# The output product of the first layer in two parts, its first four chunks inside the last stick-breaking unit

## The diff under test

Six of the eight panels of the output matrix (2 to 7) have their product made in two parts. The part over the input chunks 0 to 3 (the differential attention's output) stands in items 2 to 11 of the last stick-breaking unit, as twelve half products of 12 matmuls; VectorE adds each to `h`. The part over the chunks 4 to 7 stands behind the unit, after the panels 0 and 1, which are made whole. Two half panels arrive as one weight panel. The splits of `y` are spread over the items from item 10 of the unit before, in pieces of 1024 tokens (the last chunk in two of 512), the load of `x` into `h` starts three items earlier, the `ada` work is moved to other items, and the last item's value product stands behind the first piece of the output product.

```diff
--- before.py
+++ after.py
@@ -328,7 +328,7 @@
         def norm_out(n, k, h):
             return S("norm_out"), norm_at(NORM_OUT, n, (k, h))
 
-        SPLIT_PIECES = {"mix": 2 * KC, "y1": 2 * KC, "mem": KC, "x": 2 * KC, "y2": 2 * KC, "mlp": 2 * KC, "u2": 2 * KC, "y3": 10}
+        SPLIT_PIECES = {"mix": 2 * KC, "y1": KC + 1, "mem": KC, "x": 2 * KC, "y2": 2 * KC, "mlp": 2 * KC, "u2": 2 * KC, "y3": 10}
 
         def split_from(n):
 
@@ -380,7 +380,7 @@
             return lambda k, lo, hi: t[:, k, lo:hi]
 
 
-        def chunk_product(pe, g, b, x, h, width=T, ready=None, order=range(KC), free=None, inner=None):
+        def chunk_product(pe, g, b, x, h, width=T, ready=None, order=range(KC), free=None, inner=None, at=0):
 
             w = min(width, HALF)
             for k in order:
@@ -388,7 +388,7 @@
                     inner()
                 if ready is not None:
                     ready(k)
-                f, m = product(pe, b[:, :w], W(g, k), x(k, h * HALF, h * HALF + w), k == order[0], k == order[-1])
+                f, m = product(pe, b[:, :w], W(g, k + at), x(k, h * HALF, h * HALF + w), k == order[0], k == order[-1])
                 if k == order[0] and (h == 0 if free is None else free):
                     f.then_inc(S("weight_free"), 1)
             return m
@@ -477,6 +477,7 @@
 
 
 
+
         FIRST_CHUNKS = [("q", 0, 0), ("k", 0, 0), ("q", 0, 1), ("r", 0, 0), ("r", 0, 1), ("k", 0, 1), ("r", 0, 2), ("r", 0, 3),
                         ("v", 0, 0), ("v", 0, 1), ("t", 0, 0), ("t", 0, 1)]
 
@@ -491,10 +492,64 @@
             u, w = N_DA + j, N_DA + j + 1
             o = [("o", u - 1, 0), ("o", u - 1, 1)] if j == 0 and s == 2 else []
             if w == UNITS:
-                return [("ada", u, 0)] if s == 7 else []
+                return ([("ada", u, 0)] if s == 2 else []) + [("w",) + WO_HALVES[n] for n in WO_HALF_AT.get(s, ())]
             t = [("t", u, 1)] if j == 0 and s == 0 else []
+            if u == UNITS - 2 and s in (8, 11):
+                return [("ada", u, 0)] if s == 8 else []
             return t + o + {0: [("q", w, 0)], 1: [("q", w, 1)], 3: [("k", w, 0)], 4: [("k", w, 1)], 6: [("v", w, 0)], 7: [("v", w, 1)],
                             9: [("t", w, 0)], 10: [("t", w, 1)], 11: [("ada", u, 0)]}.get(s, [])
+
+
+
+        WO_HALVES = [(p, h) for p in range(2, KC) for h in range(2)]
+        WO_HALF_AT = {s: (s - 2,) if s < 10 else (2 * s - 12, 2 * s - 11) for s in range(2, 12)}
+        u_y1 = pair(in_u, in_y)
+
+
+        Y1 = [(k, 0, T) for k in range(KC - 1)] + [(KC - 1, h * HALF, (h + 1) * HALF) for h in range(2)]
+        Y1_AT = {(2, 10): 0, (2, 11): 1, (3, 0): 2, (3, 1): 3, (3, 3): 4, (3, 5): 5, (3, 7): 6, (3, 10): 7}
+
+        def y1_act(act, n):
+            k, lo, hi = Y1[n]
+            if n == 0:
+                act.wait_ge(S("proj_mm"), CHUNK["v", UNITS - 1, 1] + 1)
+            if k < N_DA:
+                act.wait_ge(S("da_y_ready"), k + 1)
+            elif n == KC - 1:
+                act.wait_ge(S("sb_acc"), SB_N * (k - N_DA) + SB_ITEMS.index((3, 0)) + 1)
+            else:
+                act.wait_ge(S("sb_acc"), SB_N * (k - N_DA + 1))
+            high(act, in_u(k, lo, hi), yT[:, k, lo:hi]).then_inc(S("split_high"), 1)
+
+        def y1_dve(dve, n):
+            k, lo, hi = Y1[n]
+            dve.wait_ge(S("split_high"), split_from("y1") + n + 1)
+            low(dve, in_y(k, lo, hi), yT[:, k, lo:hi], in_u(k, lo, hi)).then_inc(S("split_low"), 1)
+
+        def y1_ready(pe, h):
+            return lambda k: pe.wait_ge(*split_ready("y1", k + 1 + (h if k == KC - 1 else 0)))
+
+        def wo_half_dve(dve, c):
+            n, (what, p, h) = CHUNK[c], c
+            if n == CHUNK["w", 2, 0]:
+                dve.wait_ge(*chunk_done(("ada", UNITS - 1, 0)))
+                dve.wait_ge(S("x_in"), 80)
+                dve.wait_ge(S("x_late"), 128)
+            dve.wait_ge(S("proj_mm"), n + 1)
+            dst = hT[:, p, h * HALF:(h + 1) * HALF]
+            dve.tensor_tensor(dst, dst, bank(n % 2), ALU.add).then_inc(S("proj_evac"), 1)
+
+        def wo_pe(pe, q):
+
+            p, h = NATURAL[q]
+            a, x = divmod(p - 2, 2)
+            g = UNIT_MAIN + (3 + p if p < 2 else 5 + a)
+            first = h == 0 and (p < 2 or x == 0)
+            if first:
+                panel_in(pe, g)
+            pe.wait_ge(S("wo_evac"), q + 1)
+            chunk_product(pe, g, bank(q % 4), u_y1, h, ready=y1_ready(pe, h) if q < 2 else None, order=range(0 if p < 2 else 4, KC),
+                          free=first, at=0 if p < 2 else 4 * x - 4).then_inc(S("gemm_mm"), 1)
 
         SB_ITEMS = [(kb, half) for kb in range(4) for half in range(2)] + [(kb, 1) for kb in range(4, NT)]
         SB_N = len(SB_ITEMS)
@@ -540,6 +595,12 @@
             elif what == "o":
                 pe.wait_ge(S("osq_ready"), w + 1)
                 m = pe.matmul(b, cst("ones"), osq[:, h * HALF:(h + 1) * HALF], start=True, stop=True)
+            elif what == "w":
+                a, x = divmod(w - 2, 2)
+                if x == 0 and h == 0:
+                    panel_in(pe, UNIT_MAIN + a)
+                m = chunk_product(pe, UNIT_MAIN + a, b, u_y1, h, ready=y1_ready(pe, h) if w == 2 and h == 0 else None, order=range(4),
+                                  free=x == 0 and h == 0, at=4 * x)
             else:
                 g = 3 * w + UNIT_PANEL[what]
                 if h == 0:
@@ -555,6 +616,8 @@
 
         def chunk_act(act, c):
             n, (what, w, h) = CHUNK[c], c
+            if what == "w":
+                return
             act.wait_ge(S("proj_mm"), n + 1)
             b, cols = bank(n % 2), slice(h % 2 * HALF, (h % 2 + 1) * HALF)
             if what == "ada":
@@ -855,6 +918,8 @@
             if g < SB_ALL:
                 for c in sb_chunks(g // SB_N, g % SB_N):
                     chunk_act(act, c)
+                if divmod(g, SB_N) in Y1_AT:
+                    y1_act(act, Y1_AT[divmod(g, SB_N)])
 
         def sb_dve(dve, g):
             if g < SB_ALL:
@@ -894,9 +959,18 @@
                     da_final(dve, N_DA - 1)
                 if j == 0 and s == 2:
                     dve.wait_ge(S("av_ready"), DA_N)
-                at = (2, 3, 5) if j == 0 else (1, 3, 5)
-                if s in at:
-                    ada_dve(dve, N_DA + j, at.index(s))
+                at = {(j, s): (N_DA + j, x) for j in range(3) for x, s in enumerate((2, 3, 5) if j == 0 else (1, 3, 5))}
+                at.update({(2, 9): (UNITS - 1, 0), (2, 11): (UNITS - 1, 1), (3, 1): (UNITS - 1, 2)})
+                if (j, s) in at:
+                    ada_dve(dve, *at[j, s])
+                if (j, s) in Y1_AT:
+                    y1_dve(dve, Y1_AT[j, s])
+                for c in sb_chunks(j, s):
+                    if c[0] == "w":
+                        wo_half_dve(dve, c)
+                if g == SB_ALL - 1:
+                    dve.wait_ge(*chunk_done(("w", KC - 1, 1)))
+                    dve.sem_inc(S("wo_evac"), 2)
 
 
         ar = Arena()
@@ -2305,6 +2379,15 @@
                 sync.wait_ge(S("w_split"), m + CREDIT)
                 load_panel(2 * m, 0)
 
+            def load_wo(n):
+
+                at = 2 * UNIT_MAIN
+                if 3 <= n < 5:
+                    load_panel(at + n - 3, n % 2)
+                else:
+                    p, half = at + 2 + 2 * (n % 5), slice(n // 5 * HALF, (n // 5 + 1) * HALF)
+                    sync.dma_start(w_raw[:, n % 2, :].rearrange("p (o n) -> p o n", o=2), w_d[p:p + 2, :, half].rearrange("o p n -> p o n"))                        .then_inc(w_in[n % 2], 16)
+
             def load_ada(n):
                 if n > 0:
                     sync.wait_ge(S("ada_sum"), n)
@@ -2321,14 +2404,19 @@
             for u in range(UNITS):
                 for s in range(3):
                     load_main(3 * u + 3 + s) if u + 1 < UNITS else None
+                    if 3 * u + s == 3 * UNITS - 2:
+                        sync.wait_ge(S("w_split"), UNIT_MAIN + CREDIT)
+                        load_wo(0)
                     load_ada(3 * u + s)
-            load_main(UNIT_MAIN)
             sync.wait_ge(S("ada_sum"), 3 * UNITS)
-            load_panel(2 * UNIT_MAIN + 1, 1)
-            with loop(sync, LATER // 2 - 1) as i:
+            load_wo(1)
+            for n in range(2, KC):
+                sync.wait_ge(S("w_split"), n + (UNIT_MAIN + CREDIT - 1))
+                load_wo(n)
+            with loop(sync, LATER // 2 - 4) as i:
                 for x in range(2):
-                    sync.wait_ge(S("w_split"), 2 * i + (UNIT_MAIN + CREDIT + x + 1))
-                    load_panel(2 * i + (2 * UNIT_MAIN + 2 + x), x)
+                    sync.wait_ge(S("w_split"), 2 * i + (UNIT_MAIN + CREDIT + x + 7))
+                    load_panel(2 * i + (2 * UNIT_MAIN + 8 + x), x)
             for h in range(2):
                 for k in range(KC):
                     sync.wait_ge(S("final_dve"), KC * h + k + 1)
@@ -2384,11 +2472,8 @@
```

(23 more changed lines are left out.)

## The computation

```
ya = diff_attention(qa, ka, va, lam, g_subln[l], lam_init)
yb = stick_breaking_attention(qs, ksb, vs)
y = jnp.concatenate([ya, yb], axis=-1)
h = h + y @ w_out[l]
h = h + cross_attention(rms_norm(h, g_cross[l]), rms_norm(mem, g_mem[l]), w_xq[l], w_xkv[l], w_xo[l])
...
def block(args):                       # stick-breaking, one block of 128 queries
    z = einsum('bhqd,bhkd->bhqk', qblk, kh) * scale
    strict = kidx[None, :] < qi[:, None]
    log_beta = log_sigmoid(z)
    log_1mb = where(strict, log_sigmoid(-z), 0.0)
    between = cumsum(log_1mb, axis=3, reverse=True) - log_1mb
    a = exp(where(strict, log_beta + between, -inf))
    return einsum('bhqk,bhkd->bhqd', a, vh)
```

## Where the time went without the edit

| what | before |
|---|---|
| time, median of 3 | 2541.78 us (2541.35 to 2542.2) |
| profiled execution, its own time | 2540.19 us |
| its span | 2538.4 us |
| TensorE (PE) busy | 2391.4 us (94%), 14684 matmuls |
| VectorE (DVE) busy | 1242.5 us (49%) |
| ScalarE (ACT) busy | 794.0 us (31%) |
| GpSimd (POOL) busy | 716.1 us (28%) |
| share of the chain of waits that ended last | PE 85%, DVE 8%, ACT 4% |

### Its profile

How to read it: one execution, slowest core, us unless ns; L and a number is a source line. 1 busy time by engine, 2 the same in 40 slices (tenths; PEclk the granted TensorE clock), 3 DMA queues, 4 the chain that set the end, 5 groups by cost and what they waited for, 6 DMA issues and landing times.

```text
span 2538.4 us, 35141 instructions
## 1 busy us (share of the span) xinstructions
PE 2391.4 (94%) x14684; PEld 1812.7 (71%) x14684; DVE 1242.5 (49%) x1471; ACT 794.0 (31%) x1413; POOL 716.1 (28%) x324
## 2 busy tenths in 40 slices
PE   7999989999898799899999999999999999999997
PEld 4767665555377676677788788887867677778875
DVE  5766654343651622456315215125542846476554
ACT  4333435555722322222002002002242622254321
POOL 2312111110134521233334334434423123223222
PEclk9999999999999999999999999999999999999999
DMA  3111101110312200011111111111221001100022
GB/s 141 58 42 50 34 25 50 34 34 30 112 42 83 91 26 24 25 50 37 47 50 45 47 42 57 42 50 50 91 77 50 26 26 34 44 26 12 3 101 75
DMA packets 36507, 126.05 MB, mean 50 GB/s; under 512 B 3856, under 2 KB 4368, under 8 KB 35984
## 3 DMA queue, kind: packets, MB, share of 16 engines
q1 hardware_dynamic: 30096, 103.30, 12.9%
q10 hardware_dynamic: 6272, 20.72, 2.2%
HBM read 114.57 MB, written 8.91 MB: 49 GB/s over the span
## 4 chain that ended last, share of the span: by engine, by line
PE 85%; DVE 8%; ACT 4%; issue 1%; POOL 1%; ACTq 0%; DVEq 0%; POOLq 0%
PE PS L179 21%; PE PS L181 20%; PE PS L180 20%; PE PS L1751 2%; PE PS L799 2%; PE PS L784 2%; PE PS L639 1%; PE PS L996 1%; PE PS L662 1%; DVE y_r L189 1%; PE PS L811 1%; POOL w_lo L189 1%; PE PS L824 1%; PE PS L973 1%; DVE arena_r L189 1%
## 5 line engine op out<-in xcount | busy, mean ns | idle before, releaser
L226 POOL TENSOR_TENSOR w_hi<-w_raw,const 128x1024 fp32r<-128x1024 f32 x140 | 273.4, 1953 | 1614.2 <-PE PS L179 1452.2
L179 PE MATMUL PS<-u_r,w_hi 128*128 128x512 f32 x1280 | 520.4, 407 | 18.5 <-DVE y_r L189 5.2
L181 PE MATMUL PS<-u_r,w_lo 128*128 128x512 f32 x1280 | 507.7, 397 | 0.0
L180 PE MATMUL PS<-arena_r,w_hi 128*128 128x512 f32 (+1 forms) x1152 | 440.0, 382 | 0.0
L189 POOL TENSOR_TENSOR w_lo<-w_raw,w_hi 128x1024 fp32r<-128x1024 f32 x160 | 413.3, 2583 | 92.2 <-ACT w_hi L185 81.2
L179 PEld LDWEIGHTS PS<-u_r,w_hi 128*128 128x128 f32 x1280 | 242.0, 189 | 91.9 <-issue 10.2
L181 PEld LDWEIGHTS PS<-u_r,w_lo 128*128 128x128 f32 x1280 | 241.9, 189 | 57.2
L180 PEld LDWEIGHTS PS<-arena_r,w_hi 128*128 128x128 f32 x1152 | 217.7, 189 | 43.8 <-issue 0.7
L179 PE MATMUL PS<-h_r,w_hi 128*128 128x512 f32 x512 | 210.6, 411 | 4.1 <-DVE u_r L375 3.8
L179 PE MATMUL PS<-y_r,w_hi 128*128 128x512 f32 x512 | 201.9, 394 | 3.0 <-DVE arena_r L189 3.0
L181 PE MATMUL PS<-h_r,w_lo 128*128 128x512 f32 x512 | 202.9, 396 | 0.0
(11 more groups left out here) (388 smaller groups left out, 3711.3 us busy)
## 6 DMA issues: line engine op xcount, KB each, us to landing
w_raw<-in_w SPq DMA_DIRECT2D x184, 512.0 KB, 3.5
h<-in_xT ACTq DMA_DIRECT2D x1, 4096.0 KB, 13.6
u<-parked_stream ACTq DMA_DIRECT2D x1, 4096.0 KB, 13.0
out<-arena SPq DMA_DIRECT2D x16, 256.0 KB, 2.0
parked_stream<-h ACTq DMA_DIRECT2D x6, 512.0 KB, 2.6
h<-in_xT SPq DMA_DIRECT2D x8, 256.0 KB, 7.3
h<-in_xT ACTq DMA_DIRECT2D x8, 256.0 KB, 9.0
const<-in_const ACTq DMA_DIRECT2D x1, 1408.0 KB, 14.4
```

What stands on the lines that cost most here:

```text
L179: first = pe.matmul(out, a[0], b[0], start=start, stop=False)
L180: pe.matmul(out, a[0], b[1], start=False, stop=False)
L181: return first, pe.matmul(out, a[1], b[0], start=False, stop=stop)
L226: pool.tensor_tensor(out, src, cst("ones")[:, 0:1].broadcast_to([P, D]), ALU.mult).then_inc(S("w_high"), 1)
```

## On the chip

New time over old: 0.9981, so close to no change.

| | before | changed |
|---|---|---|
| time, median of 12 runs each | 2541.99 us | 2537.41 us |
| ratio to before, 95% interval | 1 | 0.9981 (0.9973 to 0.9988) |
| the profiled execution, its time and span | 2540.19 us, 2538.4 us | 2533.94 us, 2532.1 us |

The ratio is 4.8 us of 2542 us, faster by 0.19%, where 12.5 us were forecast. One execution of the changed kernel, of 9169.4 us, is left out of the ratio.

A forecast was written before the change was run, and what follows sets the result against it. TensorE was taken to bound the kernel where the change acts. Gains of 7.3 + 5 + 1.5 = 13.8 us, less 1.3 us, left about 12.5 us: 2529.3 us predicted, range 2523.5 to 2536.5 us.

The forecast's parts named there:

- the largest term of the forecast: In the last stick-breaking unit, at least 7.3 us of the 33.5 us of moved products vanish in waits.
- TensorE bounds this part: Last stick-breaking unit and start of output product, 639.5 to 703.0 us: TensorE busy 51.58 of 63.50 us, idle 11.9 us.
- The passage from the unit to the output product: Last result 692.25 us, product start 694.46 us after 2.33 us idling, then waits for splits, slow running; 5 us saved.
- The unit absorbs at least 7.3 of the 33.5 us of moved products: The unit before carries 33.5 us of chunks in 26.2 us more than the last, so 7.3 us vanish in waits.
- 1.3 us against it: In the last unit, 1.3 us set against the gain for items 0 and 1, without filler, and for new waits.
- The clock gives 1.5 us: Granted clock averages 0.95 over 63.5 us; the missing 0.05 is 3.2 us, of which 1.5 us count as gain.
- The strongest way to a slower kernel: Splits and twelve additions lengthen the unit's twelve items by 1.9 us each: 23 us lost, 2552 us; chance of slower 0.04.

## Review

### Why the prediction missed

Forecast were 12.5 us of gain, measured 4.8 us (ratio 0.9981, 0.9973 to 0.9988); the time of 2537.41 us lies just above the range that ended at 2536.5 us.

The main cause: in the order in which the change puts the work, TensorE waits for VectorE inside the last stick-breaking unit, 2.47 us for the last `ada` reduction (the kernel before waits 1.76 us for it, in a later item) and 1.64 us, all of it new, for an addition into `h`; matmuls at the lower clock (0.43 us apart, not 0.23 us) stood behind both. With both waits taken away, by nothing but another order of the same work (the last `ada` reduction and its small sum one item later, and the additions of the last two items ahead of the accumulation), the kernel runs at 0.9950 (0.9932 to 0.9967) and again 0.9955 (0.9939 to 0.9972) of the time before, a gain of 12.7 and 11.4 us. So this order, with the clock around it, costs 6.6 to 7.9 us.

That the reordered kernel gains what was forecast is in part luck, as the largest term of the forecast was not there. The moved products did not fill 7.3 us of idle time but about 3 us.

Point by point:

- TensorE bounds this part, and what it can win is its own idle time: held. TensorE had 14.8 us of idle time between the unit's first scores and the end of the output product; the changed kernel has 9.0 us. The matmuls are the same.
- The passage from the unit to the output product saves 5 us, as seven of eight chunks are split earlier: held. The kernel before waits there four times for VectorE, 0.59, 2.33, 1.08 and 1.82 us, together 5.8 us, and the changed one not at all. With the splits spread and no product moved, the whole stretch was 4.4 us shorter (160.2 to 155.9 us), all of it idle time, as other waits in the unit grew.
- The unit absorbs at least 7.3 of the 33.5 us of moved products: this step failed. It was read from the neighbouring unit, whose results span 72.6 us where the last unit's span 46.4 us. These are the rows of busy time by window for the two spans, in the kernel before:

```profile
568.88:641.47 72.59, 67.59 (x318) 39.38 (x314) 29.20 (x48) 43.07 (x61) 4.29 (x2) 1.00 0.20 74
645.84:692.25 46.41, 41.34 (x194) 18.74 (x190) 28.59 (x45) 32.77 (x48) 4.58 (x2) 0.96 0.16 55
```

  TensorE idles 5.00 us in the first and 5.07 us in the second, so all of the 26.2 us more are busy time, and no wait vanished. The comparison with 33.5 us does not hold either: the longer span has only four of the six chunks in it (they start at 569.54, 579.32, 593.80 and 603.78 us), and it has the first items of the last unit besides. What there was to fill were five waits in the later items, 0.65, 0.41, 0.84, 0.28 and 1.07 us, together 3.3 us; in the changed kernel 0.16 us of them are left.
- 1.3 us against it, for the items without filler and for new waits: this step failed too. In the changed kernel's trace the wait for the addition is 1.64 us, the one for the `ada` reduction is 0.7 us longer than before, and those of the first items are 0.2 us longer, together 2.6 us; in a second trace they are 1.64 us, 0.3 us less and 1.0 us more, together 2.4 us. Slow matmuls come on top. With the waits for the addition and for the last `ada` reduction taken away the stretch is 4.6 us shorter (152.8 to 148.2 us), and 5.7 us in a second pair (155.7 to 150.0 us). Both waits could be read from the diff: VectorE's list for item 1 of the last unit has a reduction of 2.7 us and a split, and TensorE's small sum in the next item needs that reduction; and two half products in each of the last two items need a bank that VectorE empties only behind its accumulation.
- The clock gives 1.5 us: it gave 1.6 us of busy time in one trace (145.45 to 143.85 us) and took 1.4 us in another of the same kernel (146.89 us). A single trace cannot carry a term of this size.
- The strongest way to a slower kernel is that the splits and additions stretch each item by 1.9 us: this did not come. With all of that work in place and another order the kernel gained 12.7 us. One item was stretched: in item 1 TensorE waits 0.8 to 1.8 us for VectorE in all kernels with the splits spread, where it waited 0.3 us before.

With the measured terms the forecast's sum comes near the result: 5.8 us of the passage and 3.1 us of filled waits, less 2.6 us of longer ones, are 6.3 us of idle time, where 5.8 us were measured in the stretch. The kernel with the other order won 9.1 and 9.5 us of idle time in its two traces: the same 5.8 and about 3 us, and the 1.8 us that the kernel before waits for the last `ada` reduction, a term that the forecast did not have, less 1.0 and 0.7 us in the first items.

On the clock the Trainium skill, page "TensorE: Matmul & The Clock Gate", section "Part 1: The HAM clock gate (the "warmup" mystery)", says that the clock gate has two levels and nothing between them, that too little activity brings the lower one, and that the number of slow matmuls at a kernel's start differs between runs of one kernel. The traces agree, and show the same in the middle of a kernel: matmuls of 512 columns start 0.23 or 0.43 us apart, and behind the same wait of 1.64 us they are slow in the two traces of the changed kernel and at full clock where only the `ada` reduction was moved.

What stays open: whether the waits cause all of the slow clock. The mean clock of the stretch was 0.98 and 0.96 with the two waits and 0.99 and 0.97 without, so the difference goes the right way in both pairs but is no larger than that between two traces of one kernel. The wait in item 1, up to 1.8 us, was taken away by no run. What each of the two other waits costs by itself is not shown either, as each was taken out alone in one execution only (2533.03 and 2533.44 us). The trace pairs differ by 4.6 and 5.7 us in the stretch and the ratios by 7.9 and 6.6 us of the whole time; the intervals reach about 2 us to each side for the changed kernel and over 4 us for the one with the other order, so they do not contradict each other.

### What to carry to other kernels

Work that fills an engine's idle time is worth what that idle time is, less the waits that it brings with it; so sum up the bounding engine's waits at those places, and do not read them from the lengths of two unlike stretches: the difference of 26.2 us here was busy time to the last 0.1 us. And list, for each place where the filler goes, what the next instruction of the bounding engine needs and where that stands in the other engines' lists. Two pieces of filler in one item over two alternating banks need the emptying of the first bank early in the list of the engine that empties it. When the clock is not the same in two traces, compare idle time in a stretch, beside its length.

### What the runs showed of the hardware

A gap of 1.64 us in TensorE's work was followed at once by matmuls 0.43 us apart in one trace (0.23 us is full speed), by such matmuls only from the fourth on in a second trace of the same kernel, and by none in a third, with the same instructions around it. The same kernel's stretch was 152.8 us at a mean clock of 0.98 and 155.7 us at 0.96, with the idle time the same within 0.2 us.

VectorE's multiplication of 128x256 by the mask, with both inputs in SBUF, took 2.43 us at one place where it takes 0.43 us elsewhere; all six traces with moved products have this. GpSimd was splitting a weight panel at that moment. The lines are of the changed kernel, VectorE first, then GpSimd:

```profile
704.54 2.43 DVE L939 TENSOR_TENSOR arena<-arena,const 128x256 f32<-128x256 f32 x1
```

```profile
704.28 2.40 POOL L189 TENSOR_TENSOR w_lo<-w_raw,w_hi 128x1024 fp32r<-128x1024 f32 x1
```

GpSimd's operation ends at 706.68 us and VectorE's at 706.97 us, so VectorE's looks as if it had waited for the other's end. The Trainium skill, page "SBUF — State Buffer", section "Who interferes with whom", says that a VectorE instruction with two inputs in SBUF and a GpSimd instruction that reads SBUF block each other in full, whichever comes first keeping the port. The lines agree. It cost nothing here, as VectorE waited 3.50 us for TensorE behind it.
